# Where five dense projections stand among the products of a triangular inverse

## The edit

`qkC`, `vB`, `vC`, `zA` and `oB` now run inside levels 1 to 5 of the inverse, one group in each level. The first slab of the group stands between tile 0's `X` and its `Y`, the second slab and the modulation products stand between tile 1's `X` and its `Y`, so that the two tiles are half a level apart. The transposes `TQ` and `TK` move ahead of `qkB`. VectorE's work for mixer C (`gla_1`, `gla_2`) and for mixer B's stabiliser is spread over the levels, the convolutions of `qkB` come after the decay terms, and ScalarE makes the gates of `zA` and `oB` during the levels. The gates get buffers of their own in `late`. No arithmetic is added or left out.

```diff
+BESIDE = [("qkC", QC), ("vB", VB), ("vC", VC), ("zA", ZA), ("oB", OB)]
...
         for lev in range(1, LEVELS):
-            s.add(*[("X", l, lev, t) for t in range(NT)])
-            if lev < 5:
-                mod_group(s, l, *LEVEL_MODS[lev - 1])
-            if lev == 1:
-                s.add(*[("RA", l, t) for t in range(NT)])
+            name, col = BESIDE[lev - 1]
             for t in range(NT):
+                s.add(("X", l, lev, t))
+                if t == 0:
+                    s.first(("in", l, 0, col))
+                    if lev == 1:
+                        s.add(*[("RA", l, u) for u in range(NT)])
+                else:
+                    if lev < 5:
+                        mod_group(s, l, *LEVEL_MODS[lev - 1])
+                    s.second(("in", l, 1, col), [(name, l, i) for i in range(2)])
                 s.add(*([("Y", l, lev, t)] if lev < LEVELS - 1 else []), ("YT", l, lev, t))
...
+            def slab(si, targets, opened, last):
+
+                n = ns[0]
+                ns[0] += 1
+                w = wsplit[:, (highs[n] - 1) % SPLITS]
+                pe.wait_ge(S("high_ready"), highs[n])
+                for job, cs, operands, starts in targets:
+                    products(opened[job][:, cs], w, 4, lambda *a: operands(4 * si, *a), si == 0 and starts, False, False)
+                pe.wait_ge(S(lows_by[n][0]), lows_by[n][1])
+                for i, (job, cs, operands, starts) in enumerate(targets):
+                    ins = products(opened[job][:, cs], w, 4, lambda *a: operands(4 * si, *a), False, True, last)
+                    if last and (i + 1 == len(targets) or targets[i + 1][0] != job):
+                        end(ins)
+                if not last:
+                    ins.then_inc(S("slab_mid"), 1)
...
-                feature_group([("qkB", l, 0), ("qkB", l, 1)])
-
-                pe.wait_ge(S("fA_ready"), (l + 1) * 12)
+
+                pe.wait_ge(S("fA_ready"), l * 12 + 8)
                 for t in range(NT):
                     for i, name in enumerate(("TQ", "TK")):
                         transposes((name, l, t), lambda j: fA[:, 4 * i + j, t * P:(t + 1) * P])
-                feature_group([("qkC", l, 0), ("qkC", l, 1)])
-                for name in ("vB", "vC"):
-                    token_group([(name, l, t) for t in range(NT)], hT)
+                feature_group([("qkB", l, 0), ("qkB", l, 1)])
...
                 for lev in range(1, 6):
...
                     for t in range(NT):
                         pe.wait_ge(S("LB_ready"), (l * 6 + lev) * NT + t + 1)
                         pe.wait_ge(S("D_ready"), (l * 5 + lev - 1) * NT + t + 1)
                         pe.wait_ge(S("DT_ready"), (l * 6 + lev - 1) * NT + t + 1)
                         scores(("X", l, lev, t), lambda hh: hd(LB, t, hh), lambda hh: hd(Dm, t, hh))
-                    if lev < 5:
-                        mod_products(l, *LEVEL_MODS[lev - 1])
...
+                        if t == 0:
+                            opened = [open_bank(key) for key in keys]
+                            slab(0, beside, opened, False)
+                            if lev == 1:
+                                pe.wait_ge(S("aj_ready"), l + 1)
+                                for u in range(NT):
+                                    row_matrix(("RA", l, u), AJ, None, u)
+                        else:
+                            if lev < 5:
+                                mod_products(l, *LEVEL_MODS[lev - 1])
+                            slab(1, beside, opened, True)
                         pe.wait_ge(S("X_ready"), (l * 5 + lev - 1) * NT + t + 1)
...
-                    if n == 0:
-                        token_group([("oB", l, i) for i in range(NT)], hT)
...
-                for name in ("zA", "zC"):
+                for name in ("zC",):
                     token_group([(name, l, t) for t in range(NT)], hT)
...
+                fill = {(1, 0): (gla_1, stabilise_1), (1, 1): (stabilise_2,), (2, 0): (stabilise_3,), (3, 0): (gla_2,)}
```

More of the change, by code:

```diff
@@ L73, in group, with first, second @@
             self.need[j] = len(self.slabs)
+    def first(self, slab):
+        self.mids += 1
+        self.slabs.append((slab, (4, W512), ("slab_mid", self.mids)))
+    def second(self, slab, jobs):
+        self.jobs += jobs
+        self.slabs.append((slab, (4, W512), ("mm_done", len(self.jobs))))
+        for j in jobs:
+            self.need[j] = len(self.slabs)
     def down(self, slabs, shape):
@@ L101, in schedule @@
         s.add(("small", l), ("turned", l))
-        for name, col, i in (("qkvA", QA, 0), ("qkvA", QA + 512, 2), ("qkvA", QA + 1024, 4), ("qkB", QB, 0),
-                             ("qkC", QC, 0)):
-            if name == "qkC":
+        for name, col, i in (("qkvA", QA, 0), ("qkvA", QA + 512, 2), ("qkvA", QA + 1024, 4), ("qkB", QB, 0)):
+            if name == "qkB":
                 s.add(*[(n, l, t) for t in range(NT) for n in ("TQ", "TK")])
@@ L108, in schedule @@
                 s.add(("cum", l), ("la", l))
-        for name, col in (("vB", VB), ("vC", VC)):
-            s.group([("in", l, k, col) for k in range(2)], [(name, l, t) for t in range(NT)])
         for t in range(NT):
@@ L132, in schedule @@
                   ("QC", l, n), ("KVC", l, n))
-            if n == 0:
-                s.group([("in", l, k, OB) for k in range(2)], [("oB", l, t) for t in range(NT)])
         for t in range(NT):
             s.add(("OA", l, t), ("OB0", l, t), ("OB1", l, t), ("OC", l, t))
-        for name, col in (("zA", ZA), ("zC", ZC)):
+        for name, col in (("zC", ZC),):
             s.group([("in", l, k, col) for k in range(2)], [(name, l, t) for t in range(NT)])
@@ L272, in hybrid_kernel @@
         cactf = sb("cactf", [P, KD])
-        late = sb("late", [P, 4 * D])
-        LATE_AT = nc.sbuf_base - 4 * 4 * D
-        part = late[:, 0:2 * W512].rearrange("p (i n) -> p i n", i=2)
         sum32 = sb("sum32", [P, P])
@@ L290, in hybrid_kernel @@
         scal = sb("scal", [P, 12, NT, 16])
+        late = sb("late", [P, 4 * D])
+        LATE_AT = nc.sbuf_base - 4 * 4 * D
+        part = late[:, 0:2 * W512].rearrange("p (i n) -> p i n", i=2)
         WORK = 18442
@@ L341, in hybrid_kernel @@
         oA, nB, oC = Dm, DT, LT
-        zA, oBg, zC = LB, XB, fC.rearrange("p a b -> p (a b)").rearrange("p (t n) -> p t n", t=NT)
+        zA, oBg, zC = [late[:, (i + 1) * D:(i + 2) * D].rearrange("p (t n) -> p t n", t=NT) for i in range(3)]
         half_t = lambda b, t: b[:, t, :].rearrange("p (f i) -> p f i", f=2)
-        bc, uc, tc1, tc2 = half_t(Dm, 0), half_t(Dm, 1), half_t(DT, 0), half_t(DT, 1)
+        bc, uc, tc1, tc2 = half_t(AC, 0), half_t(AC, 1), kw, keC
         small_T = LB[0:32, 0, 0:SEQ]
@@ L692, in token_group, with by_features, feature_group @@
                 group(keys, nslab, [(t, slice(0, wd), by_tokens(x, t, wd), True) for t in range(NT)])
-            def feature_group(keys):
+            def by_features():
                 def operands(ft):
                     return lambda k0, w, kk, xp, wp: (w[:, wp, kk, ft * P:(ft + 1) * P], hT[:, xp, k0 + kk, :])
-                group(keys, 2, [(ft // 2, slice((ft % 2) * SEQ, (ft % 2 + 1) * SEQ), operands(ft), ft % 2 == 0)
-                                for ft in range(4)])
+                return [(ft // 2, slice((ft % 2) * SEQ, (ft % 2 + 1) * SEQ), operands(ft), ft % 2 == 0) for ft in range(4)]
+            def feature_group(keys):
+                group(keys, 2, by_features())
             parts = [0]
@@ L848, in _ @@
                 for lev in range(1, 6):
+                    name = BESIDE[lev - 1][0]
+                    keys = [(name, l, i) for i in range(2)]
+                    beside = by_features() if name == "qkC" else \
+                        [(t, slice(0, W512), by_tokens(hT, t), True) for t in range(NT)]
                     for t in range(NT):
@@ L1239, in _ @@
                     done("fA_ready", act.activation(fA[:, 2 * i:2 * i + 2, :], fA[:, 2 * i:2 * i + 2, :], ACT.Silu), 2)
[L1240 to L1243, removed]
                 for t in range(NT):
@@ L1257, in _ @@
                     act.sem_inc(S("sq_ready"), 1)
-                ahead(("qkC", l, 0))
+                ahead(("qkB", l, 1))
                 act.wait_ge(S("ss_ready"), l + 1)
                 done("lnss_ready", act.activation(ssA[:], ssA[:], ACT.Ln, bias=cst[:, 0:1]))
[L1261 to L1280, removed]
                 act.wait_ge(S("zA_ready"), l + 1)
@@ L1298, in _, with values, gate @@
                         act.sem_inc(S("decayA_ready"), 1)
-                ahead(("mod", l, *LEVEL_MODS[2]))
+                for i in range(2):
+                    ahead(("qkB", l, i))
+                    act.wait_ge(S("conv_ready"), l * 16 + 12 + 2 * i + 2)
+                    done("fB_ready", act.activation(fB[:, 2 * i:2 * i + 2, :], fB[:, 2 * i:2 * i + 2, :], ACT.Silu), 2)
+                ahead(("YT", l, 1, 0))
+                act.wait_ge(S("glaexp_in"), l + 1)
```

(62 more changed lines are left out.)

## The program it belongs to

```python
mod = c_act @ w_ada[layer] + b_ada[layer]          # sh1, sc1, gt1, sh2, sc2, gt2
h = _rms(x, g_mix[layer]) * (1 + sc1) + sh1
proj = h @ w_in                                    # split into q_a..z_a, q_b..o_b, q_c..z_c
# mixer A, gated delta rule, per head and chunk of 64
a_mat = jnp.where(strict, jnp.einsum("bhnid,bhnjd->bhnij", kb, k) * decay, 0.0)
t_mat = a_mat + jnp.eye(CHUNK, dtype=a_mat.dtype)
sol = lax.linalg.triangular_solve(t_mat, rhs, left_side=True, lower=True, unit_diagonal=True)
# mixer B: mLSTM (q_b, k_b, v_b); mixer C: GLA (q_c, k_c, v_c); each then gated:
y_a = _rms(o_a, norm_a) * silu(z_a); y_b = sigmoid(o_b) * _rms(h_b, norm_b); y_c = _rms(o_c, norm_c) * silu(z_c)
x = x + gt1 * (merged @ w_o)
```

## Where the time went without the edit

| | |
|---|---|
| median of three runs | 2219.38 us |
| the profiled execution | 2221.21 us, span 2219.4 us |
| mean granted TensorE clock | 0.945 |
| TensorE matmul busy | 1992.5 us (90%) |
| VectorE busy | 1402.9 us (63%) |
| ScalarE busy | 1125.2 us (51%) |
| GpSimd busy | 568.0 us (26%) |

### Its profile

One profiled execution on the slowest core, in us unless ns is written; L12 is line 12 of the kernel. 1 busy time (PEld: TensorE's weight loads), 2 busy tenths in 40 slices (PEclk: granted clock), 3 DMA queues, 4 the chain that ended last, 5 costly groups with the idle time before them and its releaser, 6 DMA issues.

```text
span 2219.4 us, 25589 instructions
## 1 busy us (share of the span) xinstructions
PE 1992.5 (90%) x10151; PEld 1621.2 (73%) x10151; DVE 1402.9 (63%) x1304; ACT 1125.2 (51%) x949; POOL 568.0 (26%) x200
## 2 busy tenths in 40 slices
PE   4897899969996698798986999999999999999993
PEld 0795676857884497585875888888888888888882
DVE  1567482541001457755445888888888888888884
ACT  2441124434431352113434777777777777777773
POOL 4361127847772362205860000000000000000000
PEclk9899899979998799999996999999999999999997
DMA  8353228534547343318535999999999999999991
GB/s 279 119 170 130 80 86 323 193 119 150 188 155 240 118 134 133 132 58 285 200 98 195 364 361 378 353 378 362 367 365 363 377 352 380 352 381 350 378 368 69
DMA packets 153048, 548.40 MB, mean 247 GB/s; under 512 B 18588, under 2 KB 21448, under 8 KB 109912
## 3 DMA queue, kind: packets, MB, share of 16 engines
q1 hardware_dynamic: 137136, 527.47, 64.6%
q10 hardware_dynamic: 15208, 17.11, 2.4%
q0 software_dynamic: 576, 2.10, 0.3%
HBM read 541.39 MB, written 5.24 MB: 246 GB/s over the span
## 4 chain that ended last, share of the span: by engine, by line
PE 77%; DVE 12%; issue 3%; ACTq 2%; DMA 2%; ACT 2%; POOL 1%; DVEq 0%; POOLq 0%
PE bank L648 75%; DVE work L1523 5%; ACTq L1164 2%; PE bank L652 2%; POOL wsplit L600 1%; DVE work L1618 1%; DMA ring<-in_w_ada_dram 1%; DMA brt<-in_b_router_dram 1%; ACT wsplit L1125 1%; DVE work L1533 0%; DVE work L1740 0%; DVE xs L1523 0%; DMA ring<-in_w_mg_dram 0%; DVE hT L1523 0%; DVE mod L1527 0%
## 5 line engine op out<-in xcount | busy, mean ns | idle before, releaser
L648 PE MATMUL bank<-wsplit,hT 128*128 128x512 f32 (+1 forms) x4320 | 1011.8, 391 | 8.2 <-ACT wsplit L1125 2.9
L648 PEld LDWEIGHTS bank<-wsplit,hT 128*128 128x128 f32 x4320 | 805.3, 189 | 177.3 <-POOL wsplit L600 4.4
L600 POOL TENSOR_TENSOR wsplit<-ring,wsplit 128x2048 fp32r<-128x2048 f32 (+1 forms) x120 | 548.3, 4589 | 593.1 <-ACT wsplit L1125 593.0
L648 PE MATMUL bank<-wsplit,act 128*128 128x512 f32 x2088 | 499.6, 397 | 8.4 <-DVEq L1570 6.3
L2055 DVE TENSOR_TENSOR wsplit<-ring,wsplit 128x2048 fp32r<-128x2048 f32 x192 | 439.0, 2291 | 89.7 <-ACT wsplit L1427 89.3
L648 PEld LDWEIGHTS bank<-wsplit,act 128*128 128x128 f32 x2088 | 395.6, 190 | 97.9 <-DVEq L1570 7.4
L1427 ACT ACTIVATE wsplit<-ring 128x2048 fp32r<-128x2048 f32 x192 | 368.2, 1919 | 148.9 <-PE bank L648 148.6
L2055 DVE TENSOR_TENSOR wsplit<-work,wsplit 128x2048 fp32r<-128x2048 f32 x144 | 329.9, 2291 | 50.8 <-ACT wsplit L1427 50.6
L1125 ACT ACTIVATE wsplit<-ring 128x2048 fp32r<-128x2048 f32 (+1 forms) x120 | 222.8, 1869 | 246.7 <-PE bank L648 206.1
L1427 ACT ACTIVATE wsplit<-work 128x2048 fp32r<-128x2048 f32 x144 | 276.2, 1919 | 105.1 <-PE bank L648 105.0
L613 POOL DMA_INDIRECT work<-expert_rows,row_no x4 | 4.1, 1037 | 1008.2 <-issue 1008.2
(11 more groups left out here) (236 smaller groups left out, 1021.5 us busy)
## 6 DMA issues: line engine op xcount, KB each, us to landing
ring<-in_w_e_dram SPq DMA_DIRECT2D x192, 1024.0 KB, 5.7
work<-in_w_e_dram SPq DMA_DIRECT2D x144, 1024.0 KB, 5.8
ring<-in_w_ada_dram SPq DMA_DIRECT2D x48, 1024.0 KB, 6.0
ring<-in_w_in_dram SPq DMA_DIRECT2D x40, 1024.0 KB, 5.2
ring<-in_w_d_dram SPq DMA_DIRECT2D x30, 1024.0 KB, 5.0
ring<-in_w_mg_dram SPq DMA_DIRECT2D x24, 1024.0 KB, 5.3
ring<-in_w_br_dram SPq DMA_DIRECT2D x12, 1024.0 KB, 5.0
ring<-in_w_o_dram SPq DMA_DIRECT2D x8, 1024.0 KB, 5.1
```

What stands on the lines that cost most here:

```text
L600: pool.tensor_tensor(w[:, 1], ring[:, n % RING, 0:kt, 0:width], w[:, 0].bitcast(F32), ALU.subtract) \
L648: return pe.matmul(o, a, b, start=start, stop=stop, skip_group_check=True, **kw)
```

## Forecast, written ahead of the run

It took the levels as bound by VectorE and TensorE alternating. Gains and losses summed to 11 - 3 - 1 - 3 less 2 (2 us, layer 0) and 11 - 3 - 1 + 1 less 2 (6 us, layer 1): 2211 us, range 2192 to 2230.

## Measured

Faster: a run takes 0.81% less time than it did.

The changed kernel takes 2200.76 us (median of four runs, 2199.47 to 2202.89), the kernel before 2217.3 us in the same comparison: a ratio of 0.9919, 95% interval 0.9898 to 0.9941. It is faster by 0.8%. The median lies inside the predicted range (2192 to 2230 us), but the gain, 16.5 us between the medians, is about twice the 8 us that were forecast.

A forecast was written before the change was run, and what follows sets the result against it.

The forecast's parts named there:

- The levels: Levels of the inverse: dense groups in TensorE's gaps take back 11 us per layer, 9 idle and 2 from the clock.
- the term of 2 us: Levels of the inverse: 2 us more per layer from a TensorE clock near 1.0, where it was 0.93.
- the 2 us set aside for that: Loss of 2 us in each layer's sum for stalls of the weight splits.
- What made the waits: Levels of the inverse: VectorE and TensorE alternate, each level ending on VectorE's copy, as in the 1.55 us gap.
- The front: Ahead of the inverse: only qkB left to cover norms and decay terms, about 3 us of waiting per layer.
- The scan: First step of the scan: no longer covered by oB, a loss of 1 to 2 us, counted as 1 per layer.
- After the scan: Root and branches without zA: some 8 of 11 us back in layer 0, 12 us back in layer 1.
- The sum: Whole kernel: net gain of 2 us in layer 0 and 6 us in layer 1, 8 us in all.
- The strongest rival: zA's 11 us return as waiting in both layers, front stalls 5 us or more: about 2229 us; slower overall, chance 0.24.

## Afterwards

### Why the prediction was right in its direction and had half of the gain

**The main cause.** TensorE waited for VectorE all through the inverse (six levels of small products, each of which needs results of VectorE), and dense work that needs nothing from VectorE now stands in those waits. In the five levels TensorE idled 11.7 and 10.6 us in the two layers before and 2.4 and 3.3 us after, and 57.7 us of dense work added only 43.4 and 45.3 us to the levels: a gain of 14.3 and 12.3 us, against a net of about 9 us per mixer. With the small products reordered alone and no dense work between them the levels kept 54.4 and 54.7 us of 57.2 and 54.9 us and the kernel took 2212.98 us against 2218.14 us, so up to 5 us of the gain may be the order. With one group taken out of one level, 4.7 to 6.5 us of waits came back into that level, and the kernels took 2210.48 and 2207.53 us against 2200.76 us. Most of these waits stand behind operations of VectorE that GpSimd's weight split held up (4.58 and 5.02 us for what takes 0.69 us): the dense work covers such delays too, 21.3 us of them in the levels of layer 0 of the changed kernel. The change also moved VectorE's work for mixers B and C among the levels, and no run moved the part for mixer C alone; what it adds or takes is open.

**The levels: right mechanism, too small.** The prediction took back 11 us a layer, 9 of idle time and 2 of clock, less 2 for stalls of the weight splits. Measured were 14.3 and 12.3 us. The idle time recovered, 9.3 and 7.3 us, was close to the 9. The other 5 us are shorter products, and there the term of 2 us was mis-sized: TensorE is busy 98.2 us where the same pieces had 45.5 + 57.7 = 103.2 us in layer 0, at a granted clock of 0.96 in these levels against 0.91 before. 1.4 us of them are the projection `oB`, which took 12.57 us in the scan and takes 11.2 us elsewhere. TensorE never waited for a split itself; the 2 us set aside for that came as one wait of 1.43 us (1.50 us in layer 1) behind VectorE, which GpSimd's split had held up for 8.6 us.

**What made the waits.** The prediction read each level as ending on VectorE's copy, with a wait of 1.55 us as the example. That wait ends with the subtraction into `DT`, the last of VectorE's work on a tile in a level. The runs say more: VectorE was busy nearly as long in the levels as TensorE (43.5 us against 45.5 us of 57.2; 4.9 of the 43.5 us were delay by GpSimd), and each waited for the other. A dense group anywhere in the level ends TensorE's part of that. With the whole group in the middle, both tiles in step, the waits of levels 2 to 5 were gone as well (one of 0.19 us was left), though the kernel took 2210.62 us. The offset of half a level is worth about 3 us a layer in the traces, 107.4 and 107.8 us against 104.8 and 104.4 us, and that by the moment at which GpSimd's splits fall: without it they held up VectorE ahead of level 1 and TensorE waited 4.55 and 2.85 us. Some 4 us between the two medians stay without a cause.

**The front: right sign, and the cause misread.** The prediction charged 3 us a layer because the three groups that covered the norms were gone. The charge was 7.0 and 6.5 us, a wait of 5.1 us ahead of the first row matrix and 1.7 us of slow products behind it. The norms were not its cause. ScalarE made a split of 1.9 us ahead of the logarithm of the norms, and GpSimd's low split behind it held up one operation of VectorE on 8 columns for 2.96 us where it takes 0.17 us; it ended at 130.07 us, as the split ended at 130.04 us. With that split moved behind the logarithm the wait was 0.31 us, the row matrices took 13.15 us, and the kernel took 2185.74 us. So the change as made gave away 14 us that one line gets back (2199.76 to 2185.74 us in one comparison). The Trainium skill ("SBUF — State Buffer", section "SBUF: two separate sides") says that VectorE and GpSimd share a pair of SBUF ports as an exclusive lock, that an operation of VectorE with two SBUF inputs contends for it with a GpSimd instruction that reads SBUF, and that the loser blocks for the other's whole instruction. The trace agrees: the held operation reads two SBUF tensors and ends 0.03 us after GpSimd's 4.51 us.

**The scan: wrong sign, by chance of the clock.** The prediction lost 1 us a layer because `oB` no longer covers the first step. The wait it had in mind is there, 0.89 and 0.64 us behind that step. But the stretch as a whole, without `oB`, got 2.8 and 0.7 us shorter, since the first step's products took 6.95 us at a granted clock of 0.76 where they had taken 9.78 us at 0.50, the lower level of 1.2 GHz; later steps gave part of that back. This lies within what moves from one profile to the next: the same kernel's scan took 33.2 to 37.2 us.

**After the scan: about right.** The prediction had 8 of `zA`'s 11 us back in layer 0, because VectorE's branch work would set the end, and 12 in layer 1, because the `ada` slabs would come in time. Measured were 9.5 and 13.7 us. TensorE now waits 8.9 us for VectorE's part of the next modulation instead of 2.1 us in layer 0, but that part comes 23.6 us after the scan's end where it came after 31.1 us; in layer 1 the `ada` slabs, for which TensorE had waited 4.4 us in all, are there in time. Put back after the scan, `zA` made that stretch 9.7 and 10.7 us longer.

**The sum.** Forecast were 2 and 6 us; the traces show 8.8 and 9.1 us, and the medians 16.5 us. In layer 0 the levels gave 5 us more than forecast after the stalls, the scan 4 us more, the end 1.5 us more, and the front 4 us less; in layer 1 it was 3.3, 1.7 and 1.7 us more and 3.5 us less. So errors of both signs partly cancelled, and the place of the measured time inside the range owes something to luck: with the front's loss taken away the kernel takes 2185.74 us, under the lower end of 2192 us.

**The strongest rival** had `zA` coming back as waiting in full and the front stalling by 5 us or more, 2229 us. Its second half happened, with a wait of 5.1 us in each layer; its first did not. Its 2229 us also leave out the forecast's own losses in the scan and by the splits; with them, from the same terms, the sum is 2235 us.

### What to carry to other kernels

Where two engines hand a small result back and forth, look at the busy time of both in that stretch: if neither is full and they are near equal, independent work moved in between costs less than its own length (here 57.7 us of it added 43.4 us), and where exactly it stands matters less than that each round has some. Take one piece out again for a round to see what it is worth, and look at what the waits that come back stand behind. When work moves, ask also what its helpers (splits, copies, look-ahead loads on other engines) will now run beside: here a weight split of 4.5 us beside a chain of 0.2 us operations cost 14 us, nearly as much as the whole gain of 16.5 us, and one moved line got it back.

### What the runs showed of the hardware that was not expected

- GpSimd's weight split stopped VectorE's operations that read two SBUF tensors, however small: 2.96, 4.55 and 4.51 us for operations on 8 columns (0.17 us otherwise), 4.26 and 3.85 us for one on 512 columns (0.69 us otherwise). It also stopped a copy of 8 columns that reads one SBUF tensor: 4.55 us where the same copy takes 0.16 us. An operation on 512 columns that reads one tensor from SBUF and one from PSUM kept its 0.69 us in the middle of two splits of 9.46 us together.
- After a wait of 5.09 us the next 3.45 us of TensorE ran at a granted clock of 0.52, the lower level of 1.2 GHz, with 1.74 and 2.08 us for eight products that then take 1.06 us at 1.00; after a wait of 0.31 us there was no such stretch. The Trainium skill ("TensorE: Matmul & The Clock Gate", Part 1) says that the lower clock is where the array rests and that activity releases it; the trace agrees.
- The scan, with short waits all through it, ran at 0.77 in one layer and 0.90 in the other in a single profile of one kernel, 37.2 and 33.3 us.
